# Neighbourhood attention: where and by whom the queries are split, and the order of the first loads

### Which function is being tuned?

```python
def row(r):
    rs = jnp.clip(r - kh // 2, 0, rows - kh)
    q_r = lax.dynamic_index_in_dim(qg, r, axis=1, keepdims=False)   # (B, ncb, 16, H, dh)
    k_rows = lax.dynamic_slice_in_dim(kg, rs, kh, axis=1)
    v_rows = lax.dynamic_slice_in_dim(vg, rs, kh, axis=1)
    k_b = k_rows[:, :, kcol]          # 32 key columns for each block of 16 query columns
    v_b = v_rows[:, :, kcol]
    dr = rs + jnp.arange(kh) - r + NA_KH_MAX - 1
    bias = rpb_c[:, dr].transpose(0, 2, 3, 1, 4)
    s = jnp.einsum('bnqhd,brnjhd->bhnqrj', q_r, k_b).astype(jnp.float32)
    s = jnp.where(mask, s + bias[None], -jnp.inf)
    pr = jax.nn.softmax(s, axis=(-2, -1))
    o = jnp.einsum('bhnqrj,brnjhd->bnqhd', pr.astype(v.dtype), v_b)
    return o.reshape(B, GRID_W, H, dh)
```

### What does the change do?

Two columns `own` hold 1 on a head's own 64 partitions and 0 on the other's. Each query piece is written on all 128 partitions as the raw query times its column of `own`, so that the zeros are written with it, and the clearing of the buffers ahead is gone. GpSimd now writes high parts only, and VectorE the low parts, with `scalar_tensor_tensor` (raw times `own`, minus high). The low parts are spread over 8 steps of the loop at two pieces to a step: steps 23 to 30 of a pair for the next pair, steps 5 to 8 for the large pieces of the first pair. ScalarE makes the first pair's small high parts. The first pair's bias tables are loaded ahead of the large pieces of keys and queries, half of them by ScalarE's queue. The first scores wait for their own block's pieces only.

```diff
--- before.py
+++ after.py
@@ -506,6 +506,7 @@
         table = [m.sb(f"table{i}", [P, 3, TAB_ROWS, KCOLS]) for i in range(2)]
         inside = [m.sb(f"inside{i}", [P, 3, MID_ROWS, KCOLS]) for i in range(2)]
         outside = m.sb("outside", [P, MID_ROWS])
+        own = m.sb("own", [P, 2])
         probs = [m.sb(f"probs{b}", [P, MID_ROWS * KCOLS]) for b in range(4)]
         nmax = [m.sb(f"nmax{b}", [P, 1]) for b in range(2)]
         sums = [m.sb(f"sums{b}", [P, 1]) for b in range(2)]
@@ -518,7 +519,8 @@
         o_ps = m.psum("o_ps", [P, 2, BANK])
 
         consts = m.sem("consts")
-        zeroed = [m.sem(f"zeroed{i}") for i in range(2)]
+        own_ready = m.sem("own_ready")
+        q_first_hi = m.sem("q_first_hi")
         t_zeroed = m.sem("t_zeroed")
         masked = m.sem("masked")
         q_loaded = [m.sem(f"q_loaded{c}") for c in range(2)]
@@ -572,6 +574,22 @@
 
             return t[:, CHUNKS[c][0] * GRID_W:CHUNKS[c][1] * GRID_W]
 
+        def load_table(eng, h, hh):
+
+            for r in range(RB):
+                eng.dma_start(table[h % 2][hh * DH + r * CB:hh * DH + (r + 1) * CB, :, :, :],
+                              na_tab[2 * h + hh, :, :, RB - 1 - r:RB - 1 - r + TAB_ROWS, :]).then_inc(table_loaded[h % 2], 16)
+
+        def query_piece(t, h, c, hh, n):
+
+            groups = slice(CHUNKS[c][0] // RB, CHUNKS[c][1] // RB)
+            return t[h % 2][:, n, groups, hh, :].rearrange("p g (r i) -> p g r i", i=CB)
+
+        def query_raw(c, n):
+
+            groups = slice(CHUNKS[c][0] // RB, CHUNKS[c][1] // RB)
+            return q_st[:, :].rearrange("p (g r n i) -> p n g r i", r=RB, n=NCB, i=CB)[:, n, groups, :, :]
+
         @block.sync
         def _(sp):
             def load(h):
@@ -581,13 +599,14 @@
                 if h >= 1:
                     sp.wait_ge(k_lo_ready, 2 * h)
                     sp.wait_ge(q_lo_ready, 4 * NCB * h)
-                for c in range(2):
+                def load_rows(c):
                     sp.dma_start(chunk(k_st, c), chunk(k_dram[h], c)).then_inc(k_loaded[c], 16)
                     sp.dma_start(chunk(q_st, c), chunk(q_dram[h], c)).then_inc(q_loaded[c], 16)
-                for hh in range(2):
-                    for r in range(RB):
-                        sp.dma_start(table[h % 2][hh * DH + r * CB:hh * DH + (r + 1) * CB, :, :, :],
-                                     na_tab[2 * h + hh, :, :, RB - 1 - r:RB - 1 - r + TAB_ROWS, :]).then_inc(table_loaded[h % 2], 16)
+
+                load_rows(0)
+                for hh in range(1 if h == 0 else 2):
+                    load_table(sp, h, hh)
+                load_rows(1)
                 for n in range(NCB):
                     for r in range(RB):
                         sp.dma_start(v_sb[h % 2][r * KCOLS:(r + 1) * KCOLS, :, n, :],
@@ -617,28 +636,11 @@
         def _(pool):
             def queries(h, c):
 
-                rows = slice(*CHUNKS[c])
-                groups = slice(rows.start // RB, rows.stop // RB)
-
-                def piece(t, hh, n):
-                    return t[h % 2][hh * DH:(hh + 1) * DH, n, groups, hh, :].rearrange("p g (r i) -> p g r i", i=CB)
-
-                def raw(hh, n):
-                    whole = q_st[hh * DH:(hh + 1) * DH, :].rearrange("p (g r n i) -> p n g r i", r=RB, n=NCB, i=CB)
-                    return whole[:, n, groups, :, :]
-
-                done = 2 * NCB * (2 * h + c)
                 pool.wait_ge(q_loaded[c], 16 * (h + 1))
-                for hh in range(2):
-                    pool.wait_ge(q_hi_ready, done + NCB * hh)
-                    for n in range(NCB):
-                        pool.tensor_copy(piece(q_hi, hh, n), raw(hh, n)).then_inc(q_hi_ready, 1)
-                for j, hh in enumerate((1, 0)):
-                    pool.wait_ge(q_hi_ready, done + 2 * NCB)
-                    pool.wait_ge(q_lo_ready, done + NCB * j)
-                    for n in range(NCB):
-                        pool.tensor_tensor(piece(q_lo, hh, n), raw(hh, n), piece(q_hi, hh, n).bitcast(F32),
-                                           ALU.subtract).then_inc(q_lo_ready, 1)
+                for n in range(NCB):
+                    for hh in range(2):
+                        pool.tensor_scalar(query_piece(q_hi, h, c, hh, n), query_raw(c, n), own[:, hh:hh + 1], None, ALU.mult
+                                           ).then_inc(q_hi_ready, 1)
 
             def inside_rows(h):
 
@@ -659,23 +661,26 @@
                     pool.wait_ge(alibi_stored, 16 * h)
                 pool.tensor_scalar(part, part, -ratio if h == 0 else ratio, 1.0, ALU.mult, ALU.mult).then_inc(alibi_ready, 1)
 
-            for i in range(2):
-                pool.memset(q_lo[i][0:DH, :, :, 1, :].bitcast(F32), 0.0).then_inc(zeroed[i], 1)
-                if i == 0:
-                    identity_steps(pool, ident, consts)
-                    pool.memset(outside[:, :], 0.0).then_inc(masked, 1)
-                    for hh in range(2):
-                        part = outside[hh * DH:(hh + 1) * DH, :]
-                        pool.wait_ge(masked, 2 * hh + 1)
-                        pool.affine_select(out=part, in_=part, compare_op=ALU.is_ge, fill=NEG, base=CB - 1,
-                                           pattern=[[CB, MID_ROWS]], channel_multiplier=-1).then_inc(masked, 1)
-                        pool.wait_ge(masked, 2 * hh + 2)
-                        pool.affine_select(out=part, in_=part, compare_op=ALU.is_ge, fill=NEG, base=CB * (KH - 1),
-                                           pattern=[[-CB, MID_ROWS]], channel_multiplier=1).then_inc(masked, 1)
-                    pool.wait_ge(masked, 5)
-                    queries(0, 0)
-                    inside_rows(0)
-                    queries(0, 1)
+            pool.memset(own[:, :], 1.0).then_inc(own_ready, 1)
+            pool.wait_ge(own_ready, 1)
+            pool.affine_select(out=own[:, 0:1], in_=own[:, 0:1], compare_op=ALU.is_gt, fill=0.0, base=DH,
+                               pattern=[[0, 1]], channel_multiplier=-1).then_inc(own_ready, 1)
+            pool.affine_select(out=own[:, 1:2], in_=own[:, 1:2], compare_op=ALU.is_ge, fill=0.0, base=-DH,
+                               pattern=[[0, 1]], channel_multiplier=1).then_inc(own_ready, 1)
+            identity_steps(pool, ident, consts)
+            pool.memset(outside[:, :], 0.0).then_inc(masked, 1)
+            for hh in range(2):
+                part = outside[hh * DH:(hh + 1) * DH, :]
+                pool.wait_ge(masked, 2 * hh + 1)
+                pool.affine_select(out=part, in_=part, compare_op=ALU.is_ge, fill=NEG, base=CB - 1,
+                                   pattern=[[CB, MID_ROWS]], channel_multiplier=-1).then_inc(masked, 1)
+                pool.wait_ge(masked, 2 * hh + 2)
+                pool.affine_select(out=part, in_=part, compare_op=ALU.is_ge, fill=NEG, base=CB * (KH - 1),
+                                   pattern=[[-CB, MID_ROWS]], channel_multiplier=1).then_inc(masked, 1)
+            pool.wait_ge(masked, 5)
+            pool.wait_ge(own_ready, 3)
+            inside_rows(0)
+            queries(0, 1)
 
             for n in range(STEPS):
                 h, g, _n = unit(n)
@@ -701,7 +706,14 @@
                 act.activation(k_hi[h % 2][:, rows, :].rearrange("p r c -> p (r c)"), chunk(k_st, c), ACT.Copy, scale=EXP_SCALE
                                ).then_inc(k_hi_ready, 1)
 
+            load_table(act, 0, 1)
             split_k(0, 0)
+            act.wait_ge(own_ready, 3)
+            act.wait_ge(q_loaded[0], 16)
+            for n in range(NCB):
+                for hh in range(2):
+                    act.activation(query_piece(q_hi, 0, 0, hh, n), query_raw(0, n), ACT.Copy, scale=own[:, hh:hh + 1]
+                                   ).then_inc(q_first_hi, 1)
             split_k(0, 1)
 
             for n in range(STEPS + LAG):
@@ -740,10 +752,20 @@
 
             for i in range(2):
                 dve.memset(t_ps[P - KCOLS:P, i, 2 * P:3 * P], 0.0).then_inc(t_zeroed, 1)
-            dve.memset(q_hi[0][0:DH, :, :, 1, :].bitcast(F32), 0.0).then_inc(zeroed[0], 1)
-            for q in (q_hi, q_lo):
-                dve.memset(q[0][DH:P, :, :, 0, :].bitcast(F32), 0.0).then_inc(zeroed[0], 1)
+            def queries_lo(h, c, n):
+
+                for hh in range(2):
+                    if h == 0 and c == 0:
+                        dve.wait_ge(q_first_hi, 2 * n + hh + 1)
+                    else:
+                        dve.wait_ge(q_hi_ready, 2 * NCB * (2 * h + c - 1) + 2 * n + hh + 1)
+                    dve.scalar_tensor_tensor(out=query_piece(q_lo, h, c, hh, n), in0=query_raw(c, n), scalar=own[:, hh:hh + 1],
+                                             in1=query_piece(q_hi, h, c, hh, n).bitcast(F32), op0=ALU.mult, op1=ALU.subtract
+                                             ).then_inc(q_lo_ready, 1)
+
             split_k(0, 0)
+            for n in range(NCB):
+                queries_lo(0, 0, n)
 
             for n in range(STEPS + LAG):
```

(22 more changed lines are left out.)

### What does the profiler show before the change?

One profiled execution on the slowest core, in us unless ns is written; L12 is line 12 of the kernel. 1 busy time (PEld: TensorE's weight loads), 2 busy tenths in 40 slices (PEclk: granted clock), 3 DMA queues, 4 the chain that ended last, 5 costly groups with the idle time before them and its releaser, 6 DMA issues. The chain is left out here.

```text
span 3208.9 us, 49600 instructions
## 1 busy us (share of the span) xinstructions
PE 2950.7 (92%) x18187; PEld 2528.3 (79%) x18187; DVE 1588.8 (50%) x2893; ACT 1315.6 (41%) x1850; POOL 883.2 (28%) x896
## 2 busy tenths in 40 slices
PE   6999999589699999958997699999999999999698
PEld 5888888489477777746776589999999999999586
DVE  5111111466677777735443655555455555546244
ACT  4000000377577777742222244434443444445232
POOL 2321120543477777742122200110000011000000
PEclk9999999799899999988998899999999999999899
DMA  4332121555544444434334256676666667666342
GB/s 154 92 82 76 64 73 48 130 140 130 175 145 148 146 148 133 135 92 133 112 124 152 105 185 210 204 226 211 196 210 208 209 203 224 213 196 223 112 138 86
DMA packets 310779, 480.36 MB, mean 150 GB/s; under 512 B 50788, under 2 KB 239324, under 8 KB 301404
## 3 DMA queue, kind: packets, MB, share of 16 engines
q1 hardware_dynamic: 276336, 439.09, 42.1%
q0 software_dynamic: 9216, 33.56, 4.5%
q10 hardware_dynamic: 25068, 5.67, 0.9%
HBM read 385.41 MB, written 92.84 MB: 149 GB/s over the span
## 5 line engine op out<-in xcount | busy, mean ns | idle before, releaser
L2152 DVE TENSOR_TENSOR ex_w_lo<-gate_w_st,ex_w_hi 128x2048 fp32r<-128x2048 f32 x192 | 440.1, 2293 | 348.9 <-ACT ex_w_hi L2088 348.9
L2253 PE MATMUL ex_gu_ps<-ex_xt_hi,ex_w_hi 128*128 128x256 f32 x2048 | 573.5, 280 | 15.5 <-PE ex_y_ps L2274 10.9
L2254 PE MATMUL ex_gu_ps<-ex_xt_lo,ex_w_hi 128*128 128x256 f32 x2048 | 572.2, 279 | 0.0
L2255 PE MATMUL ex_gu_ps<-ex_xt_hi,ex_w_lo 128*128 128x256 f32 x2048 | 572.1, 279 | 0.0
L2088 ACT ACTIVATE ex_w_hi<-gate_w_st 128x2048 fp32r<-128x2048 f32 x192 | 367.4, 1915 | 317.6 <-PE ex_y_ps L2274 173.7
L2253 PEld LDWEIGHTS ex_gu_ps<-ex_xt_hi,ex_w_hi 128*128 128x128 f32 x2048 | 385.8, 188 | 22.3 <-issue 22.3
L2254 PEld LDWEIGHTS ex_gu_ps<-ex_xt_lo,ex_w_hi 128*128 128x128 f32 x2048 | 385.7, 188 | 0.0
L2255 PEld LDWEIGHTS ex_gu_ps<-ex_xt_hi,ex_w_lo 128*128 128x128 f32 x2048 | 385.7, 188 | 0.0
L429 PE MATMUL pr_out<-pr_h_hi,pr_w_all 128*128 128x512 f32 x1024 | 321.3, 393 | 14.1 <-DVE pr_h_lo L350 8.2
L2073 POOL DMA_INDIRECT h_res<-ex_y,ex_tokens_out x32 | 51.0, 1595 | 982.8 <-DVE ex_y L2185 935.0
L1107 DVE CUSTOM_DVE_ANT_0 df_probs<-df_s_ps,df_bias,df_nmax 128x512 f32<-128x512 f32 x384 | 272.2, 747 | 95.3 <-issue 94.7
(11 more groups left out here) (267 smaller groups left out, 5593.0 us busy)
## 6 DMA issues: line engine op xcount, KB each, us to landing
df_bias<-alibi SPq DMA_DIRECT2D x64, 1024.0 KB
gate_w_st<-in_w_gate SPq DMA_DIRECT2D x64, 1024.0 KB, 5.0
gate_w_st<-in_w_up SPq DMA_DIRECT2D x64, 1024.0 KB, 5.0
gate_w_st<-in_w_down SPq DMA_DIRECT2D x64, 1024.0 KB, 4.9
feat_t<-pr_stage SPq DMA_DIRECT2D x64, 256.0 KB, 2.4
pr_wst<-in_w_in SPq DMA_DIRECT2D x12, 1024.0 KB, 6.1
pr_xt<-in_x SPq DMA_DIRECT2D x16, 512.0 KB, 4.3
v_tok<-pr_stage SPq DMA_DIRECT2D x32, 256.0 KB, 2.0
```

What stands on the lines that cost most here:

```text
L2152: dve.tensor_tensor(w_lo[r][:, :], w_st[r][:, :], w_hi[r][:, :].bitcast(F32), ALU.subtract).then_inc(wlo_ready, 1)
L2253: pe.matmul(dst, hi[:, k, cols], xt_hi[:, k, :], start=(k == 0), stop=False)
L2254: pe.matmul(dst, hi[:, k, cols], xt_lo[:, k, :], start=False, stop=False)
L2255: mm = pe.matmul(dst, lo[:, k, cols], xt_hi[:, k, :], start=False, stop=(k == KB - 1))
```

### How fast was the old version?

| | |
|---|---|
| median of 3 runs | 3214.64 us (3213.74 to 3214.72) |
| profiled execution | 3210.59 us, span 3208.9 us |
| busy in the span: TensorE, VectorE, ScalarE, GpSimd | 92%, 50%, 41%, 28% |
| TensorE's last product of the stage before | 571.4 us |
| first instructions of the neighbourhood stage | 575.7 us |
| first products of the scores | about 589.5 us |
| last products of the scores | 801.2 us |
| large v loads of the first pair landed | about 598 us |
| granted clock in 610 to 616, 616 to 638, 650 to 656 us | 0.58, 1.00, 0.50 |
| TensorE busy in 770 to 801 us | 31.00 us, 21 units of 352 keys |
| VectorE, a unit's output scaling (L756) and reciprocal (L780) | 349 and 158 ns |

### Faster or slower?

About level: a run takes 0.18% less time than it did.

| | before | after |
|---|---|---|
| median of 12 runs | 3216.24 us (3213.50 to 3219.62) | 3210.69 us (3207.39 to 3214.21) |
| ratio | | 0.9982, 95% interval 0.9974 to 0.9990 |
| profiled execution, span | 3208.9 us | 3207.0 us |
| busy TensorE, VectorE, ScalarE, GpSimd | 92%, 50%, 41%, 28% | 92%, 50%, 41%, 27% |
| first instructions of the stage | 575.7 us | 575.9 us |

The kernel is 5.6 us faster (0.18%), a third of the 16 us forecast, and 3210.7 us lies above the forecast range of 3189 to 3209. The spans of the two profiled executions stand only 1.9 us apart, since single executions spread over 6 us; the stage itself can be read more finely. The table has the start of the first product of a unit's scores (units counted from 0 over the four pairs), taken from TensorE's timelines, and the lead of the changed kernel.

What follows compares the result with a forecast made beforehand. Away from two holes TensorE was taken to set the stage's pace, about 1.49 us a unit. Gains and costs of 12 + 12 + 2 + 2 - 11 made 17 us less, held at 16: 3199 us, range 3189 to 3209.

Steps and rivals of the forecast that it cites:

- Both holes are ScalarE's wait for an iota behind GpSimd's query split: Neighbourhood stage: TensorE stands 15.9 and 12.5 us while ScalarE waits 16.3 and 13.4 us for GpSimd's distance-map pieces.
- After the change a large high part takes GpSimd the 0.57 us of the cast, the small ones 2.5 us together: GpSimd's query split: large pieces 8 x 0.57 = 4.6 us instead of 13.3, small ones 2.5 instead of 6.2.
- The block of 21.5 us: GpSimd's block in the second hole, claimed to shrink from 21.5 us to about 9 us.
- The first hole gives 12 us: First hole, until 609.8: GpSimd through near 595, iota and values near 597; about 12 us won.
- The second hole gives 12 us and 2 us of clock: Second hole, until 650.7: wait nearly goes, about 12 us won; TensorE's clock stays up afterwards, about 2 us.
- VectorE's low parts cost 9 us in three seams, and 2 us in the first pair: VectorE at some 2.1 us a unit, 0.6 to 0.9 over pace, four units a seam: 9 us; first pair 2.
- the 0.45 to 0.5 us reckoned with: VectorE's low parts: one piece of 384 elements takes about 0.45 to 0.5 us, two pieces to a unit.
- GpSimd's shorter work in later pairs gives back 2 us: Later pairs: the slowing while GpSimd splits goes in part, about 2 us won.

### Why the forecast of 16 us came out as 5.6

The main cause, shown: GpSimd makes each high part of the queries by a multiplication that costs 2.3 times what a copy costs (1324 ns for 384 elements on each partition, against 568 for the cast of before). The forecast had priced it as a cast. GpSimd's block before its next work for the distance map (a map for a later stage, made in parts; GpSimd makes a part's first step, an iota, and ScalarE takes it up) therefore shrank from 19.6 to 16.7 us only, and ScalarE, which works in program order, went on waiting for that iota: 10.6 us in the second hole where it had been 13.4. With copies in place of the multiplications, and nothing else changed (the zeros of the other head left out), a piece took 537 ns and the kernel 3199.8 us, against 3210.7 for the changed one. By the starts of the stage's last scores, the lead over the kernel before was 13.45 us with copies and 4.35 without, so this step accounts for 9.1 us.

Some words used below: the stage works through 4 pairs of heads, each of 32 units (a group of query rows and a block of columns), and each query is a high part (rounded) plus a low part (the rest). A hole is a stretch in which TensorE stands still: it had two in the first pair of heads, of 15.9 us until 609.8 and of 12.5 us until 650.7 in the kernel before. A seam is the passage from one pair of heads to the next, of which there are three. A lead is how much earlier than in the kernel before a unit's scores start.

Step by step:

- *Both holes are ScalarE's wait for an iota behind GpSimd's query split.* Right. With the eight iotas made ahead of the split, and the split as slow as ever, the kernel took 3194.1 us; the second hole was gone, with TensorE busy in 32.3 of 33 us there. In the first the next wait stood close behind that one: TensorE still stood 8.4 us, until the values landed.
- *After the change a large high part takes GpSimd the 0.57 us of the cast, the small ones 2.5 us together.* This is the step that failed. The change does not cast, it multiplies by a column. A large piece took 1.2 to 1.3 us, the eight small ones 4.7. (The block of 21.5 us that the forecast started from had also been 19.6 in the trace: its casts took 0.47 us each there, its subtractions 0.97, and the forecast had used the averages over all pairs.) That VectorE stood idle (589.8 to 599.4 us) and the pieces still took 1.27 us each rules out that they were slow by sharing. A multiplication by a constant took 1242 ns (one run), so the column is to blame for 80 ns at most. Whether the strides of the query or the output in fp32r make the multiplication dear stays open.
- *The first hole gives 12 us.* It gave 9.1 by the fifth unit's start. 4.5 of them the stage had at its fourth unit already, ahead of the hole, as the change loads the tables earlier and has ScalarE and VectorE make the first split (the two were not tried apart); the hole itself became 4.6 shorter, 11.3 us for 15.9, and 1.8 us of that is a clearing of a buffer that GpSimd no longer does. 12 us was the ceiling: with the iotas ahead TensorE still waited for the first values until 598.1 us, and the lead was 12.1.
- *The second hole gives 12 us and 2 us of clock.* It gave 3.5 for both, 2.8 by the shorter hole; the other 0.7 are left for the clock. By the cast's price it would not have given all: with copies it gave 8.6 to 8.8, as GpSimd then stood 3.1 us for the large query piece's load, which the forecast had left out. The clock did not stay up either: behind its hole TensorE was granted 0.50 of full speed (1.2 GHz) from 650 to 656 us before and from 639 to 643 us after. Only without the hole, with the iotas ahead, was it 1.00 (2.4 GHz) all through 612 to 645 us, where the changed kernel had 0.84.
- *VectorE's low parts cost 9 us in three seams, and 2 us in the first pair.* The total of the seams came out right: 2.7, 3.3 and 2.7 us, 8.8 in all (unrounded leads). It is in part luck: a piece was dearer than the 0.45 to 0.5 us reckoned with, and yet the last four units of a pair took 1.86 to 1.96 us on average and not 2.1. Two pieces of 0.56 us alone, or 0.8 us beside GpSimd, make VectorE the slowest engine there, at up to 2.3 us a unit. With the low parts of the third and fourth pair on GpSimd those two seams went back from 1.96 and 1.87 to 1.25 us a unit, and the kernel took 3203.6 us. The first pair lost 0.8 us, not 2.
- *GpSimd's shorter work in later pairs gives back 2 us.* 1.0 us, once, of which 0.2 was lost again before the last seam: VectorE's large key split took 2430 ns on average before and 1758 after, but only the one before the last seam (3.08 us before) had held TensorE.

The sum with what the trace shows: 9.1 - 0.5 + 3.5 - 2.7 - 3.3 + 0.9 - 2.7 = 4.3 us at the stage's end (0.5 is the 0.8 of the first pair less small gains, 0.9 the 1.0 less the 0.2 and with small gains of the pairs between). The medians differ by 5.6 us, with an interval of about 3.2 to 8.4, which holds that.

What was wrong in the reasoning is small and typical: the price was taken from the instruction that the change replaces (a cast), not from one of the form that it issues. The trace of before had two multiplications by GpSimd, both fp32 and in a row: the distance map's by constants, 606 ns for 496 elements, and a later stage's by a column in memory, 855 ns for 512. For 384 elements these rates give an estimate of 0.47 and 0.64 us, which would also have been far too low against 1.32. The nearer row was another operation in the same layout, the subtraction of the low parts, 1092 ns for 384 elements over the query's strides and into fp32r. No row of the kernel before had both the operation and the layout; the range should have been wide enough to hold twice the price, since 9.1 us hung on it.

### What carries over to other kernels?

When an in-order engine waits on something cheap behind another engine's long block, move the cheap thing ahead of the block: that alone was worth 17 us here by the medians (3194.1 against 3210.7) and 15.1 by the stage's lead, on top of the change, where shortening the block by copies was worth 11 and 9.1. Alone, on the kernel before, it was not tried. Price a moved operation by its own form (copy, multiplication, two tensors; strides; type), and if no row has it, carry the doubled price through to the sum. Before an engine with slack is given work, divide that work over the steps it falls into: VectorE was busy half of the span, yet two extra pieces in one step made it the slowest engine of that step.

### What did the runs show of the hardware?

- GpSimd over 384 elements on each partition, in runs of 16, into fp32r, average of a kernel: copy 537 to 568 ns, multiplication by a constant 1242, multiplication by a column 1293 to 1361, subtraction of two tensors 997 to 1092 (on 64 partitions). The copy cost no more on 128 partitions than on 64: eight took 3.67 us on 128 and 3.78 on 64 just ahead of the second hole. The Trainium skill, "GPSIMD Engine Reference", section "Elementwise — side-by-side cycle accounting", puts an operation on two tensors at about 2.6 cycles for each element, because of its two inputs, and the best case of a loop at about 1.8. Here the multiplication with one tensor input was dearer than the subtraction with two, and the measurement decides.
- VectorE's low part with three SBUF inputs took 0.56 us when GpSimd was idle (1.12 for two at 702.18) and 0.8 beside GpSimd's distance scaling (1.61 for two at 699.98); VectorE's key split fell from 2430 to 1758 ns. GpSimd paid too: its eight large pieces took 9.8 us while VectorE was busy for 3.0 of them (10.1 in the first hole, with VectorE idle) and 10.95 in the kernel with the iotas ahead, where VectorE was busy for 9.3 of 10.9 us beside it. The Trainium skill, "SBUF — State Buffer", section "SBUF: two separate sides", says that a VectorE operation with two SBUF inputs and a GpSimd operation that reads SBUF exclude each other for the length of an instruction; the trace agrees that they lengthen one another: the large key split took 1.76 us at 652.39 in the kernel before, with GpSimd idle, and 3.08 us at 742.51, beside GpSimd's subtractions. The rows do not settle whether each is shut out for the other's whole instruction.
